# Where and how the modulation vectors of a two-layer transformer block are computed

**Trace summary.** How to read it: one execution, slowest core, us unless ns; L and a number is a source line. 1 busy time by engine, 2 the same in 40 slices (tenths; PEclk the granted TensorE clock), 3 DMA queues, 4 the chain that set the end, 5 groups by cost and what they waited for, 6 DMA issues and landing times.

```text
span 2182.0 us, 25173 instructions
## 1 busy us (share of the span) xinstructions
PE 1795.5 (82%) x9192; PEld 918.8 (42%) x9192; DVE 502.6 (23%) x1132; ACT 434.6 (20%) x841; POOL 184.6 (8%) x310
## 2 busy tenths in 40 slices
PE   1899997979978899797978389967878878789783
PEld 1544474664533344343434255545533333334331
DVE  1100155542531111010101610255421000011004
ACT  2120123353111111111111330235211111111111
POOL 0000000000011111111111000000011111111110
PEclk7999997989899999899989699979889999999997
DMA  8921210841549989999996712200659999999973
GB/s 291 363 97 39 77 39 1 307 157 43 228 153 416 413 356 417 417 381 418 392 416 256 292 40 77 77 1 0 251 216 416 413 412 406 400 402 380 413 291 135
DMA packets 142368, 561.86 MB, mean 257 GB/s; under 512 B 23578, under 2 KB 24292, under 8 KB 107108
## 3 DMA queue, kind: packets, MB, share of 16 engines
q1 hardware_dynamic: 119828, 520.08, 60.1%
q0 software_dynamic: 22464, 40.94, 5.0%
q10 hardware_dynamic: 16, 0.00, 0.0%
HBM read 610.23 MB, written 41.94 MB: 299 GB/s over the span
## 4 chain that ended last, share of the span: by engine, by line
PE 58%; DMA 25%; DVE 7%; issue 4%; ACT 4%; SPq 3%; POOLq 0%; DVEq 0%; POOL 0%; ACTq 0%
DMA wreg<-in_w_exp_up 22%; PE bank L825 18%; PE bank L404 7%; PE bank L410 6%; PE bank L846 5%; PE bank L712 4%; PE bank L377 3%; PE bank L736 2%; SPq L955 2%; DVE areg L1758 1%; PE bank L813 1%; SPq L877 1%; PE bank L811 1%; PE bank L505 1%; PE bank L687 1%
## 5 line engine op out<-in xcount | busy, mean ns | idle before, releaser
L825 PE MATMUL bank<-wreg,hreg 128*64 128x512 f32 x1152 | 282.2, 646 | 71.5 <-DMA wreg<-in_w_exp_up 70.1
L825 PE MATMUL bank<-qkreg,hreg 128*64 128x512 f32 x576 | 272.3, 629 | 46.8 <-issue 46.8
L825 PE MATMUL bank<-vreg,hreg 128*64 128x512 f32 x576 | 272.7, 629 | 0.0
L825 PEld LDWEIGHTS bank<-wreg,hreg 128*64 128x64 f32 x1152 | 93.0, 149 | 257.6 <-issue 257.5
L1713 DVE TENSOR_TENSOR tmp<-tmp,bank 128x256 f32<-128x256 f32 x72 | 30.3, 422 | 668.3 <-ACT tmp L1252 668.3
L825 PEld LDWEIGHTS bank<-qkreg,hreg 128*64 128x64 f32 x576 | 81.6, 145 | 216.5 <-issue 216.2
L404 PE MATMUL bank<-hreg,wreg 128*128 128x512 f32 (+2 forms) x416 | 159.8, 544 | 0.0
L410 PE MATMUL bank<-wreg,hreg 128*128 128x512 f32 (+1 forms) x384 | 157.0, 569 | 2.7 <-ACT hreg L1035 2.7
L1252 ACT ACTIVATE tmp<-bank 128x256 f32<-128x256 f32 x72 | 27.6, 383 | 622.0 <-PE bank L825 622.0
L846 PE MATMUL bank<-wreg,tmp 128*64 128x512 f32 x576 | 131.5, 597 | 24.0 <-issue 22.8
L846 PE MATMUL bank<-qkreg,tmp 128*64 128x512 f32 x288 | 130.3, 595 | 24.5 <-issue 24.5
(11 more groups left out here) (257 smaller groups left out, 2098.5 us busy)
## 6 DMA issues: line engine op xcount, KB each, us to landing
wreg<-in_w_exp_gate SPq DMA_DIRECT2D x72, 1024.0 KB
wreg<-in_w_exp_up SPq DMA_DIRECT2D x72, 1024.0 KB
wreg<-in_w_exp_down SPq DMA_DIRECT2D x72, 1024.0 KB
wreg<-in_w_mod SPq DMA_DIRECT2D x18, 2048.0 KB, 8.7
qkreg<-in_w_exp_gate SPq DMA_DIRECT2D x36, 1024.0 KB
qkreg<-in_w_exp_up SPq DMA_DIRECT2D x36, 1024.0 KB
qkreg<-in_w_exp_down SPq DMA_DIRECT2D x36, 1024.0 KB
vreg<-in_w_exp_gate SPq DMA_DIRECT2D x36, 1024.0 KB
```

The lines of the kernel that those rows point to most:

```text
L825: last = mm(bank[2 + h][i * SLOTS:(i + 1) * SLOTS, :].rearrange("p (a n) -> p a n", a=2), xT[:, k, i * SLOTS:(i + 1) * SLOTS], w[i][:, :, ...
```

**Timings so far.**

| | before |
|---|---|
| median of three runs | 2185.25 us (2181.4 to 2185.46) |
| the profiled execution | 2183.86 us, span 2182.0 us |
| PE busy | 1795.5 us (82%) |
| DVE busy | 502.6 us (23%) |
| ACT busy | 434.6 us (20%) |
| POOL busy | 184.6 us (8%) |
| bytes moved by DMA | 561.86 MB, mean 257 GB/s |
| chain that ended last | PE 58%, DMA 25%, DVE 7%, issue 4%, ACT 4%, SPq 3% |

**Task.**

```python
D_MODEL = 1024
DEPTH = 2
...
    cond_l = jax.nn.silu(c)
    cond_c = jax.nn.silu(c_ctx)
    h_ctx = ctx
    for layer in range(DEPTH):
...
        mod_l = (cond_l @ w_mod[layer] + b_mod[layer])[:, None, :]
        mod_c = cond_c @ w_mod[layer] + b_mod[layer]
        sh1_l, sc1_l, gt1_l, sh2_l, sc2_l, gt2_l = jnp.split(mod_l, 6, axis=-1)
        sh1_c, sc1_c, gt1_c, sh2_c, sc2_c, gt2_c = jnp.split(mod_c, 6, axis=-1)

        hl = modulate(rms_norm(x, g_pre_mix[layer]), sh1_l, sc1_l)
        hc = modulate(rms_norm(h_ctx, g_pre_mix[layer]), sh1_c, sc1_c)
        m_l, m_c = token_mixers(hl, hc, w_in[layer], w_out[layer], ...)
        x = x + gt1_l * rms_norm(m_l, g_post_mix[layer])
        hl2 = modulate(rms_norm(x, g_pre_ffn[layer]), sh2_l, sc2_l)
...
        x = x + gt2_l * rms_norm(f[:bsz * seq].reshape(bsz, seq, d), g_post_ffn[layer])
```

**Change tried.** Four of layer 0's chunks (sh1 and sc1) stay ahead of the input projection. The other eight are worked in the eight levels of layer 0's gated linear attention, one a level; layer 1's twelve stay in the attention units. A chunk is now eight products of 512 columns, and k modulo 4 picks the row group, so that four partial rows for each condition stand in the bank, and have to be added up. ScalarE (for the first four VectorE) copies the bank to SBUF; GpSimd's queue stores it to DRAM, waits, reads it back in the turned order with two DMAs into one half of the partitions, and waits again before it takes the next chunk. VectorE then adds the four partial sums of two chunks at a time and the bias. The copy of a chunk waits until the chunk two before it has been stored. Nine loads (x, ctx, the early constants, gains and biases) are waited for at the start in place of sixteen; the other seven (among them the level masks) come after the first load of w_in, and what is computed from them comes after the normalised tiles. The semaphores of the slots and of the rows read back are no longer one for each layer. The gains of gt1, sc2 and gt2 of layer 0 are computed after the levels, and the broadcasts wait for them.

```diff
-        modb = [tmp[:, 3072 + i * P:3072 + (i + 1) * P] for i in range(2)]
+
+        def modb(n, i):
+
+            return (qkreg if (n, i) in BOOT_MODS else wreg)[:, 4096 + i % 2 * 512:4608 + i % 2 * 512]
+
...
 
-        BOOT_LOADS, LATE_LOADS = 16, 11
+        BOOT_MODS = [(0, i) for i in range(4)]
+        LATER_MODS = [(0, i) for i in range(4, 12)] + [(n, i) for n in range(1, DEPTH) for i in range(12)]
+
+        ALL_MODS = BOOT_MODS + LATER_MODS
+
+        def stored_before(eng, n, i):
+
+            at = ALL_MODS.index((n, i))
+            if at >= 2:
+                eng.wait_ge(sem("mod_stored"), 16 * (at - 1))
+
+        EARLY_LOADS, BOOT_LOADS, LATE_LOADS = 9, 7, 11
+
+        def early(eng):
+
+            eng.wait_ge(sem("early_loaded"), 16 * EARLY_LOADS)
 
...
 
-            return [("mod", n, i) for n in ([0] if l == 0 else []) for i in range(12)] + \
+            return [("mod", n, i) for n, i in (BOOT_MODS if l == 0 else [])] + \
                 [("in", l, i) for i in range(len(IN_LOADS))] + \
-                [("mod", n, i) for n in range(l + 1, min(l + 2, DEPTH)) for i in range(12)] + \
+                [("mod", n, i) for n, i in (LATER_MODS if l == 0 else [])] + \
                 [("out", l, 0), ("out", l, 1), ("sh", l, 0)]
 
...
             for m, item in enumerate(static_loads(l)):
-                s = item[2] % NSLOT if item[:2] == ("mod", 0) else m % 2
+                s = item[2] if item[0] == "mod" and item[1:] in BOOT_MODS else m % 2
...
                 def mod_rows(at, n, i):
 
 
-                    b = bank_of(pe, ("modp", n, i), "g" if n == 0 else "m")
-                    w = loaded(pe, at, ("mod", n, i))[:, 0:4096].rearrange("p (k n c) -> p k c n", k=KO, c=KO)
+                    b = bank_of(pe, ("modp", n, i), "g" if (n, i) in BOOT_MODS else "m")
+                    w = loaded(pe, at, ("mod", n, i))[:, 0:4096].rearrange("p (k n) -> p k n", k=KO)
                     for k in range(KO):
-                        for g in range(4):
-                            last = mm(b[32 * g:32 * g + 32, 0:P].rearrange("p (a n) -> p a n", a=2), cnd[:, k, :],
-                                      w[:, k, 2 * g:2 * g + 2, :], start=(k == 0), stop=(k == KO - 1))
+                        g = k % 4
+                        last = mm(b[32 * g:32 * g + 32, :], cnd[:, k, :], w[:, k, :], start=(k < 4), stop=(k >= 4))
                     done(last, ("modp", n, i))
 
-                def mod_turned(n, i):
-
-                    taken(pe, ("modp", n, i))
-                    b = bank_of(pe, ("modt", n, i))
-                    r = slice(i % 2 * 64, i % 2 * 64 + 64)
-                    pick = ident.rearrange("p (g r) -> p g r", r=32)[:, :, 0:2]
-                    for a in range(2):
-                        last = mm(b[r, a * 8:(a + 1) * 8].rearrange("p (g s) -> p g s", s=2), modb[i % 2][:, a * 64:(a + 1) * 64],
-                                  pick, start=True, stop=True)
-                    done(last, ("modt", n, i))
-
                 if l == 0:
-                    for i in range(12):
+                    for i in range(len(BOOT_MODS)):
                         mod_rows(0, 0, i)
-                        if i == 0:
-                            boot(pe)
-                        else:
-                            mod_turned(0, i - 1)
-                    mod_turned(0, 11)
+                    early(pe)
 
...
@@ -536,6 +547,8 @@
                         decays(v + 1)
                     else:
                         decays_across()
+                    if l == 0:
+                        mod_rows(0, *LATER_MODS[v])
                     pe.wait_ge(sem(f"gla_qk{l}"), v + 1)
...
@@ -670,8 +683,6 @@
 
                     if l + 1 < DEPTH and u < 12:
                         mod_rows(l, l + 1, u)
-                    if l + 1 < DEPTH and 0 < u <= 12:
-                        mod_turned(l + 1, u - 1)
                     if h == 1 and t >= 2:
...
@@ -688,6 +699,7 @@
                                       ident, start=True, stop=True)
                         done(last, key + (half,))
 
+                pe.wait_ge(sem(f"gained{l}"), 1)
...
                     if l and m == 1:
                         rows_back(l - 1)
-                    if l == 0 and m == 3:
+                    if l == 0 and m == 1:
+                        early_loads()
+                    if l == 0 and item == ("in", 0, 0):
                         boot_loads()
-                    if l == 0 and item == ("in", 0, 0):
+                    if l == 0 and item == ("in", 0, 1):
                         late_loads()
-                        assert (n["boot_loaded"], n["late_loaded"]) == (BOOT_LOADS, LATE_LOADS)
+                        assert tuple(n.values()) == (EARLY_LOADS, BOOT_LOADS, LATE_LOADS)
...
+                def mod_copy(n, i):
+
+                    key = ("modp", n, i)
+                    b = product(act, key)
+                    stored_before(act, n, i)
+                    copy(modb(n, i), b[:, :], key)
 
...
+                    if l == 0 and n:
+                        mod_copy(*LATER_MODS[n - 1])
...
@@ -1179,6 +1210,8 @@
                 for u, (t, h) in enumerate(units):
                     if u + 1 < len(units):
                         exps(u + 1)
+                    if l + 1 < DEPTH and 1 <= u <= 12:
...
 
                     key = ("modp", n, i)
                     b = product(dve, key)
-                    if i >= 2:
-                        product(dve, ("modt", n, i - 2))
-                    release(V.tensor_copy(modb[i % 2], b[:, 0:P]), key)
-
-                def mod_column(n, i):
-
-                    key = ("modt", n, i)
-                    b = product(dve, key)
-                    r = slice(i % 2 * 64, i % 2 * 64 + 64)
-                    release(TT(mods[r, n, i // 2].rearrange("p (g a) s -> p a g s", a=2),
-                               b[r, 0:16].rearrange("p (a g s) -> p a g s", a=2, s=2),
-                               vec[r, n, 4 + i // 2, :].rearrange("p (g a) -> p a g", a=2).unsqueeze(3).to_broadcast([64, 2, 4, 2]),
-                               ALU.add), key)
-
-                def mod_gains(n):
-
-                    for i in range(12):
-                        taken(dve, ("modt", n, i))
-                    for j, g in ((SC1, 0), (GT1, 1), (SC2, 2), (GT2, 3)):
-                        gain = vec[:, n, g, :].unsqueeze(2).to_broadcast([P, KO, 2])
+                    stored_before(dve, n, i)
+                    release(V.tensor_copy(modb(n, i), b[:, :]), key)
+
+                def mod_sum(n, j):
+
+                    dve.wait_ge(sem("mod_back"), 32 * (ALL_MODS.index((n, 2 * j + 1)) + 1))
+                    parts = modq[:, j * 64:(j + 1) * 64].rearrange("p (g a) -> p a g", g=4)
+                    total(modr[:, :], parts).then_inc(sem("mod_summed"), 1)
+                    dve.wait_ge(sem("mod_summed"), 6 * n + j + 1)
+                    link(TT(mods[:, n, j].rearrange("p k s -> p s k"), modr[:, :].rearrange("p (s k) -> p s k", s=2),
+                            vec[:, n, 4 + j, :].unsqueeze(1).to_broadcast([P, 2, KO]), ALU.add))
+
+                def mod_gains(n, js, name):
+
+                    for j in js:
+                        gain = vec[:, n, {SC1: 0, GT1: 1, SC2: 2, GT2: 3}[j], :].unsqueeze(2).to_broadcast([P, KO, 2])
                         last = STT(mods[:, n, j], mods[:, n, j], 1.0 if j in (SC1, SC2) else 0.0, gain, ALU.add, ALU.mult)
-                    last.then_inc(sem(f"modded{n}"), 1)
+                    last.then_inc(sem(f"{name}{n}"), 1)
 
                 if l == 0:
                     normalised(0, 0)
...
-                        if i:
-                            mod_column(0, i - 1)
-                    mod_column(0, 11)
-                    mod_gains(0)
                     normalised(0, 2)
+                    mod_sum(0, SH1)
+                    mod_sum(0, SC1)
...
                 for h in range(4):
                     key = ("gs", l, "x", h)
                     b = product(dve, key)
                     release(V.tensor_copy(attx[:, h, :, :].rearrange("p t q -> p (t q)"), b[:, :]), key)
+                if l == 0:
+                    mod_sum(0, GT2)
+                    mod_gains(0, (GT1, SC2, GT2), "gained")
...
+                    if l + 1 < DEPTH and u >= 4 and u % 2 == 0 and u <= 14:
+                        mod_sum(l + 1, (u - 4) // 2)
                     finish(u)
                 for u in range(len(units), len(units) + 6):
                     finish(u)
...
                 if l + 1 < DEPTH:
-                    mod_gains(l + 1)
+                    mod_gains(l + 1, (SC1, GT1, SC2, GT2), "modded")
...
             G = nc.gpsimd
 
+            for at, (n, i) in enumerate(ALL_MODS):
+                taken(pool, ("modp", n, i))
+                pool.dma_start(modd[i % 2], modb(n, i)).then_inc(sem("mod_stored"), 16)
+                pool.wait_ge(sem("mod_stored"), 16 * (at + 1))
+                ge(pool, sem("mod_summed"), 6 * n)
```

(103 more changed lines are left out.)

**Effect.** Change in run time: +2.3%.

The kernel after the change takes 2234.47 us (median of four runs, 2230.95 to 2238.25) against 2184.98 us for the kernel before: a ratio of 1.023, 95% interval 1.021 to 1.0251. It is 49 us slower.

What follows compares the result with a forecast made beforehand. The prediction took the kernel, where the change acts, to be bound first by its start-up, then by TensorE. Start-up, levels and units summed as 2185 - 48 + 25 + 7 = 2169 us, range 2136 to 2200 us.

Steps and rivals of the forecast that it cites:

- What sets the pace: Levels and attention units: the serial store, wait, read-back, wait on GpSimd's queue sets the pace, 8 to 9 us a chunk.
- Start-up: Before the first projection: last early product near 40 us, turn and gains done near 55, about 48 us off the path.
- Levels: Layer 0's gated levels: eight chunks need about 68 us where the levels had 46, some 25 us more with last round trip.
- Units: Attention units: twelve chunks need about 102 us against 83, mostly hidden by the last units without chunks, about 7 us more.
- Products: Modulation chunks on TensorE: eight wide products instead of 32 narrow ones need about half of 3.91 us a chunk.
- The other side: Round trip 11 us beside saturated DMA: levels lose 45 us, units 30, start-up gains only 40; 2220 us; slower: chance 0.26.

**Why the prediction was wrong.**

The main cause of the 49 us is the turn, the way of the partial rows through DRAM and back as columns: a serial chain of store, wait, read, wait for each of 24 chunks. With that turn left out and all else of the change in place (the output is incomplete then, so only the start of the work counts), layer 0's output projection started at 437.3 us, against 540.7 with it and 490.0 before the change. So placement and wide products are worth 52.7 us to that mark, and the turn takes 103.4 us. With the turn put on TensorE instead, and the output complete, the kernel took 2176.2 us (ratio 0.9956 to before, interval 0.9938 to 0.9974).

The forecast was 2169 us, in a range of 2136 to 2200; measured were 2234.5. The stages below are cut by TensorE's work: the start-up ends with the first input projection, the levels' stage runs from the first scores of the gated part to the retention's products with the values, and the units' stage from there to layer 0's output projection. Point by point:

- **What sets the pace.** The prediction named this chain. That step held: in a stretch of the attention units (447.0 to 466.3 us) the chain of waits has only stores, reads, their issues and VectorE's sum of what was read. It also held that the round trip gets longer beside weight loads. With the later loads cut to an eighth of their bytes, a store landed in 2.3 us in the median in place of 4.4, reads in 2.1 in place of 3.7, and the output projection started 63.2 us sooner.
- **Start-up, forecast −48 us, measured −26.0.** This step failed. The last early product did end near 40 us (39.9), but the turn and the gains were put at 15 us behind it and took until 74.0. Only one of four round trips was counted behind the last product. In fact all four stood in line: the first product ended at 14.1 us, yet VectorE copied it at 28.3 us, because two normalised tiles, which wait for the nine early loads, stand ahead of the copy in its order:

```profile
10.46 3.64 PE L404 MATMUL bank<-wreg,cond 128*32 128x512 f32 x16 [10.46 <-DMA wreg<-in_w_mod]
...
28.33 1.28 DVE L1349 COPY qkreg<-bank 128x512 f32<-128x512 f32 x2
```

  From the first store at 29.3 us four chunks took 44 us. Without the turn the first projection started at 46.2 us, with it at 77.2.
- **Levels, forecast +25 us, measured +41.5.** Eight chunks were put at 68 us. They took 78.6 (first store issued at 271.1, last read landed at 349.7), 9.8 each where 8 to 9 was the estimate. A store or a read took 5.8 to 7.2 us beside weight loads and 2.0 to 2.5 in their pauses; the first two chunks had both legs long (14.4 and 13.3 us), the next four one of the two (9.6 to 9.9), the last two neither (6.0). The chain also begins only 11 us into the stage, behind the first product and its copy, and VectorE waited 9.3 us for the last rows; the prediction had no term for those 11 us. Without the turn the stage was 13.9 us longer than before: that is the price of the eight products themselves.
- **Units, forecast +7 us, measured +33.6.** This step failed by most, 26.6 us. Twelve chunks took 117.5 us (399.9 to 517.5) where 102 was forecast, and 121.8 from the start of the first product; before, the twelve products took 78.7 us (378.6 to 457.3) where the forecast had 83. And the last four units, which carry no chunk, were to hide most of it. From the last read's landing to the output projection the kernel after needs 23.3 us; before, from the end of the last chunk's product (457.3 us) to it, 32.7. So of 43.1 us more for the chunks 9.4 were hidden: VectorE waits for the last chunk's rows in the 15th of the 16 units. All along the stage the sums stand in the middle of VectorE's stream: it waited 64.9 us for the reads in six of them, and TensorE waited 42.2 us for VectorE.
- **Products, forecast about half.** A chunk takes 1.92 us at full clock in place of 3.91. This held, but where TensorE stands idle for the chain its clock falls: in the units' stage the granted clock is 0.75 on average, 0.91 before, and a chunk's products took 3.54 or 3.64 us after waits of 2.6 and 3.1 us, with a granted clock of 0.52 and 0.50, the 1.2 GHz level.
- **The other side.** The prediction's case for a slower kernel had the right mechanism, a round trip of 11 us beside saturated DMA engines, and 2220 us. At a mean of 9.8 us a chunk the kernel passed it by 14 us, since the start-up gained 26 us and not the 40 of that case. A chance of 0.26 for slower was too small for a chain whose pace was estimated from one store on idle DMA engines (2.9 us) and one beside loads (10.1 us), and was put nearer to the idle one.

What pays it back partly: issuing the next store beside the read-back, instead of after it, brought the kernel to 2185.6 us, the time of before. On the mark of the output projection that is 48.3 us (492.4 against 540.7), so about half of the turn's price is that the two legs stand in line.

**What to carry to other kernels.**

A small round trip through DRAM is cheap by itself (2.3 us out, 2.0 back here), but a queue that waits for each leg pays the latency of both for every item, and beside a full weight stream each leg took about three times as long (5.8 to 7.2 us in the levels); multiply the loaded latency by the number of items in line, from the first one, and compare it with the work that it stands behind. Check also what stands ahead of the first link in an engine's own order: here a copy that could run at 14 us ran at 28. Where TensorE is already full, turning on it is not free either; before moving work there, take the row of an idle engine (the start-up, the units) and the row of a full one (the levels) apart.

**What the runs showed of the hardware that was not expected.**

Behind a stretch of many weight loads with few columns TensorE's granted clock stood lower, although the engine was busy all the time. With the turn on TensorE, a window of the levels before the first turn and two windows of a level with one (the last numbers are granted clock, DMA share and GB/s):

```profile
240.00:250.00 10.00, 10.00 (x82) 7.05 (x82) 5.16 (x8) 3.14 (x6) 0.00 (x0) 1.00 0.58 206
260.30:264.00 3.70, 3.70 (x33) 2.26 (x32) 1.29 (x2) 1.19 (x2) 0.00 (x0) 1.00 0.12 15
264.00:268.00 4.00, 4.00 (x40) 3.31 (x40) 2.50 (x4) 0.00 (x0) 0.00 (x0) 0.62 0.98 354
```

TensorE is busy in all three, but right behind 16 loads with two columns each (262.10 to 264.12 us) the granted clock is 0.62 on average, and a product of 256 columns with its pair takes 1.06 us in place of 0.59. A level of 10.25 us is 1.6 us more than its parts at full clock (4.76, 1.85 and 2.01 us): over the four levels that took so long some 6.5 us, on top of the turn's own 16 in all eight. The weight stream alone does not do it: with the turn left out altogether the granted clock was 1.00 from 250 to 260 us, in the same levels, beside a DMA share of 0.95. That the fall is due to those loads was read from this order and this comparison, and not isolated by a run.

With the next store issued beside the read-back the fourth store of the start-up landed after 12.05 us, the longest of all, beside 2 MB and 3 MB loads and reads of 32-byte pieces on its own queue; how much each of these adds wasn't measured.
